# One group layout for all token blocks, and stage places worked out per group, in a two-layer mixer and expert kernel

## The diff under test

The groups become eight pairs: items 0 and 1, until now two groups of one item each, form one group. The rule of `on_dve` that gave item 1 half of its additions to DVE goes, so that item 1 has 3 of 8 there as other items have. The places of the front's stages in the common time were constants, the same for all groups; they now come from `stages(g)`, which gives each stage a share of the unit by a written length, that of the heads by the width of the group's attention. Nothing of what is computed for a pair changes, and no wait other than that for the second item's `x` in the shared buffer, whose count follows the groups.

```diff
-GROUPS = [[0], [1], [2, 3], [4, 5], [6, 7], [8, 9], [10, 11], [12, 13], [14, 15]]
+GROUPS = [[0, 1], [2, 3], [4, 5], [6, 7], [8, 9], [10, 11], [12, 13], [14, 15]]
...
 def on_dve(s):
     n, k = divmod(s, SLOTS)
-    if n == 1:
-        return k % 4 >= 2
     if n >= ITEMS - 2 or k >= SLOTS - 16 and n == last(GROUP_OF[n]):
         return k % 4 == 3
     return k % 8 in (3, 6, 7)
...
+def stages(g):
+    nb = len(GROUPS[g])
+    heads = sum(1.3 + 4.8 * w / 1024 for _, _, w in head_widths(g))
+    lengths = (("N", 5 + 2 * nb), ("E1", 26 * nb), ("SSM", 24 * nb), ("HD", heads), ("WO", 14.5 * nb),
+               ("N2", 6 + 1.5 * nb), ("WQ", 18.5 * nb), ("R", 25))
+    unit = 0.99 / sum(length for _, length in lengths)
+    out, at = {}, 0.0
+    for name, length in lengths:
+        out[name] = (at, length * unit)
+        at += length * unit
+    return out
+
+
+PLAN = [stages(g) for g in range(NG)]
+
+
 def head_times(g):
-    spans = [0.5 + w / 1024 for _, _, w in head_widths(g)]
-    unit = 0.22 / sum(spans)
-    out, at = [], 0.425
+    spans = [1.3 + 4.8 * w / 1024 for _, _, w in head_widths(g)]
+    at, length = PLAN[g]["HD"]
+    out = []
     for span in spans:
-        out.append((at, span * unit))
-        at += span * unit
+        out.append((at, length * span / sum(spans)))
+        at += length * span / sum(spans)
     return out
...
 def ssm_times(g):
-    unit = 0.19 / len(GROUPS[g])
-    return [(0.225 + i * unit, unit) for i in range(len(GROUPS[g]))]
-
-
-F_X, F_N = -0.01, 0.0
-F_E1, D_E1 = 0.035, 0.0265
-F_E2, D_E2 = 0.23, 0.04
-F_WO, D_WO = 0.66, 0.018
-F_N2 = 0.738
-F_H2T = 0.772
-F_WQ, D_WQ = 0.79, 0.024
-F_ST2, D_BLK = 0.895, 0.115
+    at, length = PLAN[g]["SSM"]
+    unit = length / len(GROUPS[g])
+    return [(at + i * unit, unit) for i in range(len(GROUPS[g]))]
+
+
+class Times:
+    def __init__(self, g):
+        plan = PLAN[g]
+        self.n, self.d_n = plan["N"][0], plan["N"][1] / 2
+        self.e1, self.d_e1 = plan["E1"][0], plan["E1"][1] / 7.2
+        self.e2, self.d_e2 = plan["SSM"][0], plan["SSM"][1] / 4.2
+        self.wo, self.d_wo = plan["WO"][0], plan["WO"][1] / 4
+        self.n2, self.d_n2 = plan["N2"]
+        self.wq, self.d_wq = plan["WQ"][0], plan["WQ"][1] / 4.2
+        self.r, self.d_r = plan["R"]
+
+
+TIMES = [Times(g) for g in range(NG)]
...
-                    act.wait_ge(s_xe[i], 16 * (g + 1 if i == 0 else g - 1))
+                    act.wait_ge(s_xe[i], 16 * (g + 1))
...
                 for i, n in enumerate(seqs):
-                    at = base + F_ST2 + D_BLK * i
+                    at, u = base + tm.r + 1.15 * tm.d_r * i, tm.d_r
```

More of the change, by code:

```diff
@@ L290, in chunks @@
                 ahead = 0.02 if g else 1.0
+                tm = TIMES[g]
                 for name in STREAM:
                     if name in EARLY1:
-                        at = F_E1 + D_E1 * EARLY1.index(name)
+                        at = tm.e1 + tm.d_e1 * EARLY1.index(name)
                     elif name in EARLY2:
-                        at = F_E2 + D_E2 * EARLY2.index(name)
+                        at = tm.e2 + tm.d_e2 * EARLY2.index(name)
                     elif name in WO:
-                        at = F_WO + D_WO * WO.index(name)
+                        at = tm.wo + tm.d_wo * WO.index(name)
                     else:
-                        at = F_WQ + D_WQ * WQ.index(name)
+                        at = tm.wq + tm.d_wq * WQ.index(name)
                     if g == 0 and FIRST[name] < RING:
@@ L308, in early_x @@
             def early_x(g):
-                yield g - 1 + F_X
+                yield g - 1 - 0.01
                 if g > 0:
@@ L335, in params @@
             def params():
-                yield -1 + F_X + 0.001
+                yield -1 - 0.009
                 for l in range(DEPTH):
@@ L399, in early @@
                 T = nb * P
-                base = g - 1
+                base, tm = g - 1, TIMES[g]
                 for i, n in enumerate(seqs):
                     for r in range(2):
-                        yield base + F_N + 0.012 * i + 0.008 + 0.003 * r
+                        yield base + tm.n + tm.d_n * (i + 0.6 + 0.2 * r)
                         dve.wait_ge(s_hTp, 2 * n + r + 1)
@@ L409, in early @@
                            wide(n1[:, L, 4 * r:4 * r + 4], P), ALU.mult).then_inc(s_hTr, 1)
-                yield base + F_E1 + D_E1 * 3
+                yield base + tm.e1 + tm.d_e1 * 3
                 dve.wait_ge(s_evA, 10 * g + 3)
@@ L424, in early @@
                 for j in range(1, 4):
-                    yield base + F_E1 + D_E1 * (3 + 0.3 * j)
+                    yield base + tm.e1 + tm.d_e1 * (3 + 0.3 * j)
                     for i in range(6):
@@ L430, in early @@
                 dve.tensor_copy(hist[:, :, :], pre[:, :, T:T + 3]).then_inc(s_cpre, 1)
-                yield base + F_E1 + D_E1 * 5.3
+                yield base + tm.e1 + tm.d_e1 * 5.3
                 dve.wait_ge(s_evA, 10 * g + 6)
@@ L436, in early @@
                 tt(d8(0), d8(0), bias, ALU.add).then_inc(s_sp, 1)
-                yield base + F_E1 + D_E1 * 6.3
+                yield base + tm.e1 + tm.d_e1 * 6.3
                 dve.wait_ge(s_a, 2 * g + 1)
@@ L441, in early @@
                     op1=ALU.mult).then_inc(s_a, 1)
-                yield base + F_E1 + D_E1 * 7.0
+                yield base + tm.e1 + tm.d_e1 * 7.0
                 dve.wait_ge(s_evA, 10 * g + 7)
@@ L466, in early @@
                 dve.sem_inc(s_prod, 1)
-                yield base + F_E2 + 0.9 * D_E2
+                yield base + tm.e2 + 0.9 * tm.d_e2
                 dve.wait_ge(s_pj, 12 * g + 9)
@@ L553, in mix @@
                 for c in range(4):
-                    yield base + F_WO + D_WO * c + 0.014
+                    yield base + tm.wo + tm.d_wo * (c + 0.9)
                     dve.wait_ge(s_o, 4 * g + c + 1)
@@ L562, in mix @@
                 for i, n in enumerate(seqs):
-                    yield base + F_N2 + 0.013 * i + 0.006
+                    yield base + tm.n2 + tm.d_n2 * (0.3 * i + 0.25)
                     dve.wait_ge(s_rs2, n + 1)
@@ L573, in mix @@
                 for c in range(4):
-                    yield base + F_WQ + D_WQ * c + 0.027
+                    yield base + tm.wq + tm.d_wq * (c + 1.05)
                     dve.wait_ge(s_sc, 4 * g + c + 1)
@@ L578, in mix @@
                     wk = [(AR[4], AR[0])[i][:, j * P:(j + 1) * P] for i, j in halves]
-                    yield from top16(base + F_WQ + D_WQ * c + 0.027, D_WQ / 4, src, wk,
+                    yield from top16(base + tm.wq + tm.d_wq * (c + 1.05), tm.d_wq / 4, src, wk,
                                      [t8[:, i, j, :] for i, j in halves], [ti[:, i, j, :] for i, j in halves])
@@ L593, in mix @@
                     n2 = TOPK * TOPK
-                    yield from top16(at + 0.008, 0.011, [cand[:, h * n2:(h + 1) * n2] for h in range(PH)],
+                    yield from top16(at + 0.09 * u, 0.115 * u, [cand[:, h * n2:(h + 1) * n2] for h in range(PH)],
                                      [work[:, h * n2:(h + 1) * n2] for h in range(PH)],
                                      [bv[:, h, :] for h in range(PH)], [bp[:, h, :] for h in range(PH)])
-                    yield at + 0.055
+                    yield at + 0.55 * u
                     gt = gate[:, n % 4, :, :]
@@ L605, in mix @@
                     for t in range(2):
-                        yield at + 0.06 + 0.018 * t
+                        yield at + (0.6 + 0.18 * t) * u
                         then(tt(hot, wide(baf[:, t, :], TOPK), iota16[:, None, :].to_broadcast((P, SLOTS, TOPK)),
@@ L612, in mix @@
                         then(ins)
-                        yield at + 0.07 + 0.018 * t
+                        yield at + (0.7 + 0.18 * t) * u
                         then(dve.tensor_reduce(eid[:, t, :], hot, AX, ALU.add))
@@ L617, in mix @@
                     ts(idx[:, n % 4, :], eid[:, 0, :], float(lay * NEXP), None, ALU.add).then_inc(s_idx, 1)
-                    yield at + 0.10
+                    yield at + 0.97 * u
                     dve.wait_ge(s_ge, n + 1)
@@ L722, in early @@
                 T = nb * P
-                base = g - 1
+                base, tm = g - 1, TIMES[g]
                 for i, n in enumerate(seqs):
                     xs = AR[4 + i]
-                    yield base + F_N + 0.012 * i
+                    yield base + tm.n + tm.d_n * i
                     tables(LOG)
-                    act.wait_ge(s_xe[i], 16 * (g + 1 if i == 0 else g - 1))
+                    act.wait_ge(s_xe[i], 16 * (g + 1))
                     if i == 0 and g > 0:
@@ L744, in early @@
                 for c in range(3):
-                    yield base + F_E1 + D_E1 * (c + 0.9)
+                    yield base + tm.e1 + tm.d_e1 * (c + 0.9)
                     act.wait_ge(s_pj, 12 * g + c + 1)
@@ L748, in early @@
                 for c in range(2):
-                    yield base + F_E1 + D_E1 * (3 + c + 0.9)
```

(45 more changed lines are left out.)

## What the kernel has to compute

```python
DEPTH, SEQ, D_MODEL, TOKEN_BLOCK, PEER_HEADS, PEER_TOPK = 2, 1024, 1024, 128, 4, 16

for i in range(DEPTH):
    h = rmsnorm(x, norm1_w[i])
    x = x + hybrid_mixer(h, ...)      # h @ w_in (1024 x 2824); attention over all earlier tokens, 4 heads of 64;
                                      # ssd_scan, 8 heads of 64; short convolution; concatenated @ w_out (1024 x 1024)
    h = rmsnorm(x, norm2_w[i])
    x = x + peer_ffn(h, ...)
return rmsnorm(x, final_norm_w)

def peer_ffn(h, w_q, sub_keys, u, v):
    q = einsum('bsd,de->bse', h, w_q)                  # 1024 x 1024
    scores = einsum('bshtk,tnk->bshtn', q, sub_keys)   # 4 heads x 2 halves x 128 keys
    s_top, i_top = lax.top_k(scores, 16)
    best, pos = lax.top_k(all 16 x 16 sums of the two halves, 16)
    expert, gate = (the index of each), softmax(best)
    act = gelu(sum_d h * u[expert])                    # 64 experts for each token
    return sum over the 64 of gate * act * v[expert]
```

## The kernel as it stood

| | |
|---|---|
| time, median of 3 runs | 3738.05 us (3736.44 to 3738.49) |
| the profiled execution's own time | 3733.51 us |
| span of the profile | 3731.7 us |
| PE busy | 2948.7 us (79%) |
| DVE busy | 2675.9 us (72%) |
| ACT busy | 1026.6 us (28%) |
| POOL busy | 1211.5 us (32%) |
| DMA moved | 1282.37 MB, mean 344 GB/s |
| chain that ended last, by engine | PE 52%, DVE 22%, DMA 11%, issue 8%, ACT 6% |

### One profiled run, no edit

The page is one execution under the profiler, slowest core; times in us unless marked ns, Lnnn a source line. Parts: engine busy times, 40 slices in busy tenths (PEclk is TensorE's granted clock), DMA queues, the critical chain, the costliest instruction groups (busy, mean ns, idle before and its releaser), DMA issues.

```text
span 3731.7 us, 33033 instructions
## 1 busy us (share of the span) xinstructions
PE 2948.7 (79%) x10792; PEld 1887.5 (51%) x10792; DVE 2675.9 (72%) x5583; ACT 1026.6 (28%) x2010; POOL 1211.5 (32%) x1039
## 2 busy tenths in 40 slices
PE   8587688589796978969787897869789697985666
PEld 7454565356463655637454563536546364552222
DVE  2575565777768877688768877688776886788665
ACT  2131222222422224222331234223242223422111
POOL 0132212133432334323442334323343332433443
PEclk9789898889897999979898898979999798997888
DMA  6498767498998998979998899988999898998998
GB/s 240 200 398 347 288 241 274 164 394 353 374 378 315 371 373 325 366 314 399 373 401 325 364 365 396 378 316 358 369 370 358 322 400 329 343 356 329 422 412 343
DMA packets 181033, 1282.37 MB, mean 344 GB/s; under 512 B 21120, under 2 KB 21376, under 8 KB 27904
## 3 DMA queue, kind: packets, MB, share of 16 engines
q0 software_dynamic: 147456, 1073.81, 72.6%
q1 hardware_dynamic: 31104, 198.07, 13.2%
q10 hardware_dynamic: 2304, 8.39, 0.6%
HBM read 1271.80 MB, written 8.39 MB: 343 GB/s over the span
## 4 chain that ended last, share of the span: by engine, by line
PE 52%; DVE 22%; DMA 11%; issue 8%; ACT 6%; POOL 1%; SPq 0%; DVEq 0%; ACTq 0%
PE acc L1186 22%; DMA ring<-in_peer,idx 10%; PE pD L962 7%; DVE ring L683 6%; PE pA L1128 6%; PE pA L1151 5%; PE pC L962 2%; PE pD L969 2%; DVE XB L658 2%; ACT L703 1%; DVE ar L546 1%; DVE ar L631 1%; PE pC L969 1%; DMA wst<-in_w_all 1%; POOL ring L382 1%
## 5 line engine op out<-in xcount | busy, mean ns | idle before, releaser
L382 POOL DMA_INDIRECT ring<-in_peer,idx x1024 | 1209.1, 1181 | 2492.4 <-PE acc L1186 2098.4
L1186 PE MATMUL acc<-ring,diag 128*128 128x512 f32 x2648 | 1396.3, 678 | 445.5 <-ACT diag L922 409.9
L683 DVE CUSTOM_DVE_ANT_0 ring<-ring,H 128x1024 f32<-128x1024 f32 x1024 | 1232.3, 1223 | 292.1 <-DMA ring<-in_peer,idx 282.3
L1186 PEld LDWEIGHTS acc<-ring,diag 128*128 128x128 f32 x2648 | 560.9, 219 | 1128.0 <-issue 606.4
L658 DVE SCALAR_TENSOR_TENSOR XB<-ring,wgt,XB 128x1024 f32<-128x1024 f32 x362 | 465.1, 1285 | 20.2
L911 ACT ACTIVATE gel<-dots 128x4 f32<-128x4 f32 x256 | 52.5, 205 | 1345.0 <-DVE dots L683 1343.8
L962 PE MATMUL pD<-hTx,wst 128*128 128x256 f32 (+1 forms) x1536 | 366.8, 398 | 48.0 <-ACT kT L739 22.7
L703 ACT ACT_TABLE_LOAD x296 | 379.8, 1283 | 19.3 <-DVE XB L671 9.1
L962 PEld LDWEIGHTS pD<-hTx,wst 128*128 128x128 f32 x1536 | 301.6, 209 | 122.9 <-issue 39.1
L922 ACT ACTIVATE diag<-ident,wgt 128x128 f32<-128x128 f32 x662 | 220.4, 392 | 316.1 <-DVE wgt L648 316.0
L1151 PE MATMUL pA<-hTx,wst 128*128 128x256 f32 (+1 forms) x1024 | 215.3, 366 | 2.2 <-ACT hTx L867 2.2
(11 more groups left out here) (186 smaller groups left out, 2646.4 us busy)
## 6 DMA issues: line engine op xcount, KB each, us to landing
wst<-in_w_all SPq DMA_DIRECT2D x152, 1024.0 KB, 9.2
ring<-in_w_all SPq DMA_DIRECT2D x19, 1024.0 KB, 15.5
ring<-in_peer,idx POOLq DMA_INDIRECT x1024, 9.7
ar<-in_x SPq DMA_DIRECT2D x8, 512.0 KB, 3.8
XB<-in_x SPq DMA_DIRECT2D x8, 512.0 KB, 7.9
stream<-XB ACTq DMA_DIRECT2D x8, 512.0 KB, 4.6
ar<-stream SPq DMA_DIRECT2D x8, 512.0 KB, 3.8
XB<-stream SPq DMA_DIRECT2D x8, 512.0 KB, 9.3
```

Source lines behind the costliest of these rows:

```text
L382: pool.indirect_dma_start(ring[:, s % RING, :], None, peer[:, :], bass.IndirectOffsetOnAxis(idx[:, n % 4, k:k + 1], 0)).then_inc(s_land[s ...
L683: dve.tensor_tensor_reduce(u, u, H[:, n % 3, :], 1.0, 0.0, ALU.mult, ALU.add, dots[:, k:k + 1]).then_inc(s_dot, 1)
L1186: mm = pe.matmul(acc[:, j * 512:(j + 1) * 512], diag[:, r % RD, :], ring[:, s % RING, D + j * 512:D + (j + 1) * 512], start=(k == 0), stop ...
```

## Timing with the edit

The edit saved 1.1% of the run time.

The changed kernel takes 3693.86 us (median of 4 runs, 3687.59 to 3696.19) against 3737.24 us before (4 runs): ratio 0.9886, 95% interval 0.9868 to 0.9905, so 43 us or 1.1% faster.

What follows compares the result with a forecast made beforehand. The prediction took the longer first front as wholly on the path setting the end: 240 us, then a 430 us stretch, puts item 2's idx at 670 instead of 744; 74 us saved plus 8 for places gives 3656 us, range 3595 to 3710.

Steps and rivals of the forecast that it cites:

- the 8 us put down for the new places: Whole kernel: new places give WO and WQ more of the unit, the heads less; an unpriced better order, put at 8 us gain.
- The first front, forecast 240 us: Start to first idx: 140 us now plus 99 for the second item, all on the path that sets the end.
- The terms for the projections: First front: a feature chunk takes 3.67 us for one item, 6.91 for a pair; 11 input chunks add some 36 us.
- WO (16 us more): First front: WO takes 16.25 us for one item, so the second item adds 16 us.
- the query chunks (13 more): First front: the 4 query chunks add some 13 us for the second item.
- The term for the second item's scan and heads: First front: estimated at 24 us, with norms and part of the ranking put separately at 10 us.
- The reason given: First front: the 24 and 10 us rest on all between projections and WO taking about that for item 0.
- The full stretch beside items 2 and 3, forecast 430 us: From first idx to item 2's: one ordinary stretch of 128 slots, some 430 us, likened to that from item 8's to item 10's.
- Slack: Room for a better order, from PE busy 79% and gathers at 33 GB/s shortly before an idx; 8 us gain added.
- the weight chunks of item 1's own front: Item 1's front: its own 15 chunks of weights go with it; no time was given for them.
- The way to slower: Seven stretches: back and front wait for each other, 460 us each instead of 440, about 3810 us; slower overall given 0.08.

## Looking back

### Why the forecast was right in its direction and range, and where its steps missed

The forecast was 3656 us in a range of 3595 to 3710; the kernel took 3693.86 us, 43 us under the kernel before where 81 were forecast. In the profiled executions the span fell by 37 us: 49 were gained up to item 2's expert indices where the forecast had 74, the 8 us put down for the new places did not come, and the six stretches behind lost 11. The range held in part because it was wide; these three misses all went the same way.

**The main cause** is the grouping of items 0 and 1. With the pairs (and the common slot rule that goes with them) and the old places the kernel took 3689.58 us, ratio 0.9878 to the kernel before; with the old slot rule for item 1 put back into the changed kernel, 3690.83 us; with the new places and the old groups, 3725.87 us, ratio 0.998. The gain lies between the start and item 2's expert indices: 743 us before, 694 after. Before, the front of item 1 (251 us) and that of items 2 and 3 (352 us) each had only 64 slots beside them; after, one front of a pair has 128 beside it (438 us), for a first front of 256 us where it was 141. That is 603 us less 438 less 115: 50 us. The work of PE is not what fell: up to item 2's indices it was busy 550.5 us before and 546.9 after, and idle for 193 us before and 147 after, so 46 of the 50 us are PE's idle time.

**The first front, forecast 240 us, took 256.** The terms for the projections (a chunk 3.67 to 6.91 us), WO (16 us more) and the query chunks (13 more) were near: a chunk of the pair took 7.07 us, WO 29.2 us after 16.2 (13 more), and the query projection 37.4 us after 20.7 (17 more); that these two misses cancel is luck. The term for the second item's scan and heads was mis-sized: 24 us was written down. Projections, scan and waits between them went from 52 us (10.80 to 62.75) to 105 (16.03 to 120.87), 53 more, of which 36 had been given to the projections; that leaves 17. The heads went from 13.0 to 33.6 us, 20.6 more. Together some 38 us for 24. The second item's attention is twice as wide, since it also looks at the first block, and a head of it takes 4.8 us (137.32 to 142.11) where one of item 0 takes 2.95 (67.85 to 70.80). To put the second item down for as much as the first was one fault: in causal attention the second block is not a copy of the first. The reason given, that all between the projections and WO took about that for item 0, is not what the rows show: its heads lie there, 13.0 us, and only with the scan and waits among its projections, some 12 us (the 52 us less 11 chunks of 3.67), does it come to about 24.

TensorE worked at its lower clock in the heads, after the change (windows before, in and behind the heads, the first three rows) and before it (the last row, in its heads):

```profile
96.00:121.00 25.00, 22.68 (x118) 18.93 (x119) 12.08 (x24) 4.23 (x11) 0.00 (x0) 0.94 0.05 14
...
126.00:154.00 28.00, 21.40 (x66) 13.25 (x65) 6.61 (x14) 6.24 (x21) 0.00 (x0) 0.50 0.72 302
...
160.00:184.00 24.00, 23.63 (x110) 20.47 (x108) 2.39 (x4) 0.00 (x0) 0.00 (x0) 1.00 0.00 0
...
68.00:75.70 7.70, 5.50 (x17) 3.11 (x17) 1.43 (x4) 2.10 (x8) 0.00 (x0) 0.50 1.02 429
```

After the change PE is busy in 21.4 of the 28 us of the heads at a granted clock of 0.50, that is 1.2 GHz; just before them and behind them it is 0.94 and 1.00. The Trainium skill, "TensorE: Matmul & The Clock Gate", Part 1, says that the lower level is the default and that activity lifts it. The trace agrees as far as it goes: 0.50 in the heads, with their short pieces and gaps of about 1 us, and 1.00 in the unbroken WO. The heads of the kernel before ran at 0.50 too, and a head of item 0 takes 2.95 us in both, so the clock does not explain the growth; what the lower clock costs there is not measured.

**The full stretch beside items 2 and 3, forecast 430 us, took 438**, and 431 with the old places. The like of it was taken from a later stretch, and was near enough; item 2's indices came at 694 us for the 670 of the forecast.

**The new places, forecast to give 8 us, gave nothing that shows with the pairs,** and 7 us (ratio 0.998, interval 0.9966 to 0.9993) with the old groups, which the pairs replace. The pairs with old places (0.9878, interval 0.9861 to 0.9895) and with new ones (0.9886, 0.9868 to 0.9905) do not differ. The six stretches between the indices of items 2 and 14 took 2639 us before, 2650 after, and 2640 with pairs and old places. Slack had been read from PE's 79% and from one window of 8 us in which 33 GB/s were moved; over the six stretches DMA moved 359 GB/s before the change and was busy 0.91 of the time. After it, DMA was at 0.90 of them and PE busy in 2190.74 of 2650 us:

```profile
694.00:3344.00 2650.00, 2190.74 (x7901) 1408.88 (x7900) 2012.18 (x4162) 743.82 (x1455) 899.93 (x768) 0.89 0.90 357
```

What the new places did change is ScalarE's order: here are the table loads on the pages of the changed kernel, and of pairs with old places:

```profile
L724 ACT ACT_TABLE_LOAD x241 | 309.2, 1283 | 7.9 <-POOL maskn L391 3.2
```

```profile
L701 ACT ACT_TABLE_LOAD x291 | 373.4, 1283 | 20.2 <-DVE XB L669 10.0
```

Fifty fewer loads, 64 us of ScalarE's time, and the kernel is no faster: ScalarE, busy 26% of the span, does not set the pace. The waits of the six stretches moved. In the kernel before the rows on PE's additions are

```profile
PEld acc L1186 <- ACT diag L922: 266.7, 72, 10.9
PE acc L1186 <- ACT diag L922: 233.9, 71, 10.1
ACT diag L922 <- DVE wgt L648: 202.8, 101, 7.7
```

and in the kernel after (us in total, times, longest)

```profile
PEld acc L1207 <- ACT diag L943: 328.9, 83, 16.3
ACT diag L943 <- DVE wgt L669: 320.3, 108, 12.5
PE acc L1207 <- ACT diag L943: 288.7, 75, 15.4
```

PE's additions wait 55 us more for the scaled diagonals, which wait 118 us more for DVE's weights. With pairs and old places the diagonals waited for the weights 203 us, as in the kernel before, and with the new places and the old groups 322, as in the changed kernel: the new places lengthen this wait, not the pairs. In return PE waited less for ScalarE in the front (for one input of the projections, 59 us with pairs and old places and 14 in the changed kernel). In sum PE was idle for 466 us of these stretches before and 459 after, while its busy time rose from 2172 to 2191 us for as many instructions, at a granted clock of 0.89 after 0.90. Over whole executions the mean granted clock was 0.877 to 0.883 in every one of 24 runs with the new places, and 0.884 to 0.894 in all 19 with the old ones on the chip of the experiments. That the order of the stages lowers the clock a little, and that this and the longer wait for the weights take back what ScalarE saved, is a reading of these rows; no run separates it.

**What the forecast left out: bytes.** It counted the weight chunks of item 1's own front among what goes, 15 of them where there are 19 (11 for the projections, 4 for WO, 4 for the queries), and gave them no price. When the 19 chunks, 1 MB each, were copied once more beside the front of items 2 and 3, the changed kernel took 31 us longer, 3725.28 us. DMA's busy time rose by about 41 us and the stretch by 31, so in a full stretch, with DMA at 91%, one us of DMA work cost some 0.75 us. The weights of item 1's front lay in a stretch where DMA was at 87% and were 20 MB in all. If the same price held there, an estimate from these two figures, they would be worth some 30 to 40 of the 50 us (31 us for as many chunks, or 0.75 of the 50 us by which DMA's busy time fell, 507 to 457), and the rest would be the slots that now fill the stretch that had DMA at 66%. This split is not settled: to load less in item 1's front of the kernel before would tell, and that was not run. The copy also writes, so its price is that of a copy and not of a load. It went out on the queue of SyncE, and the gathers on that of GpSimd; the Trainium skill, "DMA: Bandwidth & Descriptors", Issuing engines are not separate DMA queues, says that both end on the same 16 DMA engines and interleave. The trace agrees: the gathers' median time to landing rose from 9.6 to 13.7 us and their stretch grew by 31 us, with PE's and DVE's work unchanged.

**The way to slower** that was named, back and front holding each other up in every stretch (460 us each), did not come: no stretch of the changed kernel was over 452 us.

### What to carry to other kernels

Where a long front is hidden behind a back of many equal slots, count how many slots stand beside each front: a front with too few leaves the DMA engines idle, and joining two short groups can pay although the first front, which nothing hides, gets longer by almost a whole item (115 us on 141 here). Price the longer first front stage by stage from the rows, with the width that the second item really has, and price the bytes that go as well. An order that saved an engine busy a quarter of the time 50 table loads gave nothing here.

### What of the hardware was not expected

Copying 19 chunks of 1 MB inside the chip's memory beside a full stretch added 46 us to the time of the queue that they shared with the weights, 2.4 us for each copy. The last 128 gathers, with no front beside them, ran at 388 GB/s and took 350 us with DMA busy 95% of it, 2.6 us of the DMA engines for each 1 MB slot. So a copy, which both reads and writes the memory (over the execution 19.9 MB more were read and 19.9 MB more written), was no dearer for the engines than a gathered slot that only reads it.
